# Feed-forward up tiles on the unnormalised input, with the norm's token factor applied behind PSUM

## The diff under test

Eight tiles of `x` times the norm's gain, without the token's factor, are split into high and low parts (`raw_hi`, `raw_lo`) right behind each residual addition, into memory that holds the queries, keys and pooling input of the attention before. All up tiles are products of these. Their token factor, copied from PSUM once (`spread_ffn`), is multiplied in by VectorE as each tile leaves PSUM, into the padded tile; ScalarE's last tap reads that. The splits of the last three chunks ahead of the feed-forward stand behind the residual additions, the modulation chunks stand behind the first two up tiles, and the loads of the first three up chunks come ahead of those of `ada`. The factor of the token commutes with the product over features, so that the result differs in rounding alone.

```diff
         pick = sb("pick", [P, 2])
         warm = sb("warm", [P, 1])
         kept = sb("kept", [P, KEPT])
+        gates_at = NCONST - KEPT + 12 * TOK + 4 * 272
+        with nc.sbuf_tensor("below_gates", [P, gates_at], F32):
+            with nc.sbuf_tensor("raw_pair", [P, 2, KT, TOK], F32R) as raw_pair:
+                raw_hi, raw_lo = raw_pair[:, 0], raw_pair[:, 1]
         arena = sb("arena", [P, 32768])
 
         def V(name, n=1, at=0):
...
 
             for h in range(2):
                 load(FFN + h, up, h)
+            for h in range(2):
+                load(FFN + 2 + h, up, 2 + h)
                 ada_load(ADA_EARLY + 4 + 2 * h)
                 ada_load(ADA_EARLY + 5 + 2 * h)
+            load(FFN + 4, down, 0)
             for q in range(1, NF):
-                ffn_loads(q)
+                if q > 1:
+                    ffn_loads(q)
                 n = ADA_EARLY + 8 + q - 1
                 if n < ADA - 8:
                     ada_load(n)
...
 
             load_sqrt()
             for k in range(KT):
-                split(W_OUT + k + AHEAD)
+                if k < 5:
+                    split(W_OUT + k + AHEAD)
                 act.wait_ge(S("x_added"), k + 1)
+                act.activation(raw_hi[:, k], xres[:, k], ACT.Copy, scale=V("norm_ffn_g", 1, k)).then_inc(S("norm_hi"), 1)
                 square(k, sq)
-
-            norm(1)
+                if k >= 5:
+                    split(W_OUT + k + AHEAD)
+
+            act.wait_ge(S("norm_ssq"), 2)
+            act.activation(rstd[:, 0:2], bank[7][:, 0:2], ACT.Sqrt, bias=V("eps"), scale=1.0 / D).then_inc(S("norm_std"), 1)
 
             act.wait_ge(S("pads_zero"), 2)
 
...
                 b = FFN + 3 * q - 1 if q else FFN
                 for h in range(2):
                     split(b + h + AHEAD, i, 12)
-                    act.wait_ge(chunk_used, b + h + 1 + 12 * i)
+                    act.wait_ge(S("up_scaled"), 2 * q + h + 1)
                     if q:
 
                         act.wait_ge(S("conv_done"), 2 * (q - 1) + h + 1 + 8 * i)
 
                         act.wait_ge(S(("silu", "ffn_act")[h]), q + 4 * i)
-                    act.activation(upad[:, h, 2:258], bank[h][:, 0:TOK], ACT.Copy)
-
-                    act.activation(cv[:, h], bank[h][:, 0:TOK], ACT.Identity, scale=column("conv_w", (2 * q + h) * 3 + 2, 24, i),
+
+                    act.activation(cv[:, h], upad[:, h, 2:258], ACT.Identity, scale=column("conv_w", (2 * q + h) * 3 + 2, 24, i),
                                    bias=column("conv_b", 2 * q + h, 8, i)).then_inc(S("up_taken"), 1)
                 act.wait_ge(S("conv_done"), 2 * q + 1 + 8 * i)
                 if q:
...
                     dve.tensor_tensor(x_lo[:, k], mixed[:, k], x_hi[:, k].bitcast(F32), ALU.subtract).then_inc(S("mixed_lo"), 1)
             split(BRANCH + 7 + AHEAD)
 
+            def raw_low(k):
+
+                dve.wait_ge(S("norm_hi"), KT + k + 1)
+                dve.scalar_tensor_tensor(raw_lo[:, k], xres[:, k], V("norm_ffn_g", 1, k), raw_hi[:, k].bitcast(F32), ALU.mult, ALU.subtract)\
+                   .then_inc(S("norm_lo"), 1)
+
             for k in range(KT):
-                split(W_OUT + k + AHEAD)
+                if k < 5:
+                    split(W_OUT + k + AHEAD)
                 dve.wait_ge(chunk_used, W_OUT + k + 1)
                 dve.tensor_tensor(xres[:, k], bank[k % 4][:, 0:TOK], xres[:, k], ALU.add).then_inc(S("x_added"), 1)
-            dve.memset(upad[:, :, 0:2], 0.0).then_inc(S("pads_zero"), 1)
+                if k:
+                    raw_low(k - 1)
+                if k == KT - 1:
+                    raw_low(k)
+                if k >= 5:
+                    split(W_OUT + k + AHEAD)
+            own.mark(dve.memset(upad[:, :, 0:2], 0.0))
             dve.wait_ge(S("x_added"), KT)
-            norm(1, V("norm_ffn_g", 8))
+            dve.wait_ge(S("norm_std"), 2)
+            dve.reciprocal(rstd[:, 0:2], rstd[:, 0:2]).then_inc(S("norm_column"), 1)
+            dve.wait_ge(S("norm_spread"), 1)
+            spread_ffn = mixb[:, 0]
+            own.after(dve.tensor_copy(spread_ffn, bank[7][:, TOK:2 * TOK]))
+            dve.sem_inc(S("pads_zero"), 1)
+            dve.sem_inc(S("norm_y"), KT)
 
 
             def ffn_step(q, i=0):
 
                 b = FFN + 3 * q - 1 if q else FFN
                 for h in range(2):
-                    dve.wait_ge(S("up_taken"), 2 * q + h + 1 + 8 * i)
-
-                    tap = [column("conv_w", (2 * q + h) * 3 + t, 24, i) for t in range(2)]
-                    own.mark(dve.scalar_tensor_tensor(cv[:, h], upad[:, h, 1:257], tap[1], cv[:, h], ALU.mult, ALU.add))
+                    dve.wait_ge(chunk_used, b + h + 1)
+                    dve.tensor_tensor(upad[:, h, 2:258], bank[h][:, 0:TOK], spread_ffn, ALU.mult).then_inc(S("up_scaled"), 1)
                     if (q, h) != (NF - 1, 1):
                         split(b + h + AHEAD, i, 12)
-                    own.wait()
+                    dve.wait_ge(S("up_taken"), 2 * q + h + 1 + 8 * i)
+
+                    tap = [column("conv_w", (2 * q + h) * 3 + t, 24, i) for t in range(2)]
+                    own.after(dve.scalar_tensor_tensor(cv[:, h], upad[:, h, 1:257], tap[1], cv[:, h], ALU.mult, ALU.add))
                     dve.scalar_tensor_tensor(cv[:, h], upad[:, h, 0:256], tap[0], cv[:, h], ALU.mult, ALU.add)\
                        .then_inc(S("conv_done"), 1)
                 if 0 < q < NF - 1:
...
                 reduce(W_OUT + k, bank[k % 4][:, 0:TOK])
                 if k >= 2:
                     sum_squares(1, k - 2, sq)
-            pe.wait_ge(S("x_added"), KT - 1)
+            pe.wait_ge(S("x_added"), KT - 2)
+            pe.wait_ge(lo_ready, FFN + 1)
+            for k in range(KT):
+                pe.wait_ge(S("norm_lo"), KT + k + 1)
+                c = slice(k * P, k * P + P)
+                m = three(bank[0][:, 0:TOK], w_hi[:, FFN % RING, c], w_lo[:, FFN % RING, c], raw_hi[:, k], raw_lo[:, k], k == 0, k == KT - 1)
+                if k in (3, 5):
+                    sum_squares(1, KT - 2 + (k == 5), sq)
+            m.then_inc(chunk_used, 1)
+            norm_spread(1, rstd)
+            reduce(FFN + 1, bank[1][:, 0:TOK], xh=raw_hi, xl=raw_lo)
+            pe.wait_ge(S("x_added"), KT)
             pe.wait_ge(S("c_wide"), KT + 1)
-            modulation(ADA_EARLY, ADA_EARLY + 2)
-            sum_squares(1, KT - 2, sq)
-            sum_squares(1, KT - 1, sq)
-            modulation(ADA_EARLY + 2, ADA_EARLY + 3)
-            norm_spread(1, rstd)
-            modulation(ADA_EARLY + 3, ADA_EARLY + 5)
-
-            reduce_fresh(FFN, "norm_lo", KT)
-            modulation(ADA_EARLY + 5, ADA_EARLY + 8)
+            modulation(ADA_EARLY, ADA_EARLY + 8)
 
             def ffn_step(q, i=0):
 
                 b = FFN + 3 * q - 1
                 for h in range(2):
-                    pe.wait_ge(S("up_taken"), 2 * q - 1 + h + 8 * i)
-                    reduce(b + h, bank[h][:, 0:TOK], i, 12)
+                    pe.wait_ge(S("up_scaled"), 2 * q - 1 + h)
+                    reduce(b + h, bank[h][:, 0:TOK], i, 12, xh=raw_hi, xl=raw_lo)
                 pe.wait_ge(S("ffn_lo"), q + 4 * i)
                 spread(b + 2, bank[4:8], f_hi[:, :], f_lo[:, :], q == 1, False, i, 12)
 
```

More of the change, by code:

```diff
@@ L289, in build @@
         upool = tiles(A(4 * 272), 4, 272)
+        assert A.at == gates_at
         gates = tiles(A(16 * TOK), 16)
@@ L1263, in ffn_step @@
                 for h in range(2):
+                    dve.wait_ge(chunk_used, b + h + 1)
+                    dve.tensor_tensor(upad[:, h, 2:258], bank[h][:, 0:TOK], spread_ffn, ALU.mult).then_inc(S("up_scaled"), 1)
+                    if (q, h) != (NF - 1, 1):
+                        split(b + h + AHEAD, i, 12)
                     dve.wait_ge(S("up_taken"), 2 * q + h + 1 + 8 * i)
                     tap = [column("conv_w", (2 * q + h) * 3 + t, 24, i) for t in range(2)]
-                    own.mark(dve.scalar_tensor_tensor(cv[:, h], upad[:, h, 1:257], tap[1], cv[:, h], ALU.mult, ALU.add))
-                    if (q, h) != (NF - 1, 1):
-                        split(b + h + AHEAD, i, 12)
-                    own.wait()
+                    own.after(dve.scalar_tensor_tensor(cv[:, h], upad[:, h, 1:257], tap[1], cv[:, h], ALU.mult, ALU.add))
                     dve.scalar_tensor_tensor(cv[:, h], upad[:, h, 0:256], tap[0], cv[:, h], ALU.mult, ALU.add)\
```

## The computation

```python
def hybrid_layer(x, ...):
    ...
    x = x + mixed @ w_out

    h2 = rmsnorm(x, norm_ffn_g)
    up = causal_depthwise_conv(h2 @ w_up, conv_w, conv_b)     # three taps over the tokens
    gate, val = jnp.split(up, 2, axis=-1)
    return x + (jax.nn.silu(gate) * val) @ w_down

def rmsnorm(x, g):
    y = x * lax.rsqrt(jnp.mean(x * x, axis=-1, keepdims=True) + EPS)
    return y * g
```

## Where the time went without the edit

| what | us |
|---|---|
| time, median of 3 runs | 681.93 (676.78 to 694.12) |
| time of the profiled execution | 682.08 |
| its span, slowest core (5) | 680.2 |
| spans of the eight cores | 669.0 to 680.2 |
| TensorE busy | 565.6 (83%) |
| VectorE busy | 430.7 (63%) |
| ScalarE busy | 311.1 (46%) |
| DMA | 149.07 MB, mean 219 GB/s |
| chain that ended last: TensorE, DMA, VectorE | 65%, 16%, 10% |

### One profiled run, no edit

How to read it: one execution, slowest core, us unless ns; L and a number is a source line. 1 busy time by engine, 2 the same in 40 slices (tenths; PEclk the granted TensorE clock), 3 DMA queues, 4 the chain that set the end, 5 groups by cost and what they waited for, 6 DMA issues and landing times.

```text
span 680.2 us, 14161 instructions; the slowest of 8 cores (669.0 to 680.2 us)
## 1 busy us (share of the span) xinstructions
PE 565.6 (83%) x5810; PEld 500.8 (74%) x5810; DVE 430.7 (63%) x801; ACT 311.1 (46%) x614; POOL 102.4 (15%) x143
## 2 busy tenths in 40 slices
PE   6799999999998999999999999999888873233333
PEld 5699989999885999999999996898778742000001
DVE  3444888886745778886888758565533226964444
ACT  4555444477534666665666654566523412200001
POOL 0007810000000000000000001000592004233330
PEclk9899999999997999999999999989989878555555
DMA  8983468584593677776779951556554414999994
GB/s 224 302 237 109 152 196 268 170 293 132 192 307 116 219 247 246 249 246 219 239 237 295 306 164 62 195 187 217 160 171 173 187 64 136 324 339 328 344 333 180
DMA packets 35777, 149.07 MB, mean 219 GB/s; under 512 B 4096, under 2 KB 4608, under 8 KB 30464
## 3 DMA queue, kind: packets, MB, share of 16 engines
q1 hardware_dynamic: 30528, 112.89, 51.0%
q0 software_dynamic: 4608, 33.56, 14.6%
q10 hardware_dynamic: 576, 1.71, 0.8%
HBM read 148.01 MB, written 0.13 MB: 218 GB/s over the span
## 4 chain that ended last, share of the span: by engine, by line
PE 65%; DMA 16%; DVE 10%; issue 5%; ACT 3%; SPq 0%; POOL 0%; DVEq 0%; POOLq 0%; ACTq 0%
PE bank L1737 15%; PE bank L1738 15%; PE bank L1739 15%; DMA arena<-in_uv,arena 10%; DMA raw<-in_w_in 4%; PE bank L2219 4%; DMA raw<-in_w_up 2%; PE bank L2044 2%; ACT w_hi L645 1%; DVE w_lo L1045 1%; PE bank L2384 1%; PE bank L1777 1%; PE bank L2341 1%; PE bank L1787 1%; PE bank L2301 1%
## 5 line engine op out<-in xcount | busy, mean ns | idle before, releaser
L1737 PE MATMUL bank<-x_pair,w_hi 128*128 128x256 f32 x800 | 233.4, 292 | 12.3 <-ACT arena L724 5.0
L1738 PE MATMUL bank<-x_pair,w_hi 128*128 128x256 f32 x800 | 227.8, 285 | 0.0
L1739 PE MATMUL bank<-x_pair,w_lo 128*128 128x256 f32 x800 | 227.6, 285 | 0.0
L1045 DVE TENSOR_TENSOR w_lo<-raw,w_hi 128x1024 fp32r<-128x1024 f32 x122 | 151.4, 1241 | 61.4 <-ACT w_hi L645 60.9
L1737 PEld LDWEIGHTS bank<-x_pair,w_hi 128*128 128x128 f32 x800 | 154.9, 194 | 21.6 <-issue 9.2
L1738 PEld LDWEIGHTS bank<-x_pair,w_hi 128*128 128x128 f32 x800 | 154.9, 194 | 0.1
L1739 PEld LDWEIGHTS bank<-x_pair,w_lo 128*128 128x128 f32 x800 | 154.8, 194 | 0.0
L645 ACT ACTIVATE w_hi<-raw 128x1024 fp32r<-128x1024 f32 x122 | 128.4, 1053 | 22.3 <-DMA raw<-in_w_in 13.1
L2384 PE MATMUL bank<-arena 128*32 128x256 f32 x256 | 34.4, 634 | 72.9 <-DVE arena L1604 72.9
L2384 PEld LDWEIGHTS bank<-arena 128*32 128x32 f32 x256 | 6.7, 142 | 100.0 <-DVE arena L1604 99.7
L1596 DVE SCALAR_TENSOR_TENSOR arena<-arena 128x1024 f32<-128x1024 f32 x32 | 39.3, 1228 | 41.9 <-DMA arena<-in_uv,arena 41.8
(11 more groups left out here) (349 smaller groups left out, 828.1 us busy)
## 6 DMA issues: line engine op xcount, KB each, us to landing
raw<-in_w_in SPq DMA_DIRECT2D x54, 512.0 KB, 5.2
arena<-in_ada SPq DMA_DIRECT2D x48, 512.0 KB, 6.6
raw<-in_w_up SPq DMA_DIRECT2D x44, 512.0 KB, 5.8
raw<-in_w_down SPq DMA_DIRECT2D x22, 512.0 KB, 5.8
spare<-in_w_q SPq DMA_DIRECT2D x5, 1024.0 KB, 6.4
raw<-in_w_branch SPq DMA_DIRECT2D x8, 512.0 KB, 7.2
raw<-in_w_out SPq DMA_DIRECT2D x8, 512.0 KB, 5.5
spare<-in_w_out SPq DMA_DIRECT2D x8, 512.0 KB, 4.4
```

Source lines behind the costliest of these rows:

```text
L1045: dve.tensor_tensor(w_lo[:, s], raw[:, s], w_hi[:, s].bitcast(F32), ALU.subtract).then_inc(lo_ready, 1)
L1737: pe.matmul(o, w, xh, start=start, stop=False, skip_group_check=True)
L1738: pe.matmul(o, w, xl, start=False, stop=False, skip_group_check=True)
L1739: return pe.matmul(o, wl, xh, start=False, stop=stop_, skip_group_check=True)
```

## Measured

The kernel now needs 0.79% less time.

The kernel after takes 673.97 us (median of 6 runs) against 679.52 us for the kernel before (6 runs): ratio 0.9921, 95% interval 0.9899 to 0.9943, or 5.4 us with an interval of 3.9 to 6.9. The profiled execution took 672.19 us, with spans of 661.8 to 670.4 us by core.

The account below looks back on a forecast made before the run. The prediction took TensorE to bound the feed-forward steps; seam work of 11.7 to 12.2 us in place of 19.8 gains about 8 us, lasting to the end, giving 673 us, about 1.3% faster, range 666 to 680.

Parts of the forecast that it names:

- the two first up tiles no longer wait for the norm: Seam ahead of step 1: both tiles start on raw sums when the w_out tiles end, gaining about 8 us.
- TensorE bounds the feed-forward: Feed-forward steps, 232 to 300 us: TensorE busy all 68.00 us at granted clock 1.00, 8.6 us a step.
- the added scaling on VectorE fits below it: Each feed-forward step: two multiplications add 0.85 us, making VectorE about 7.9 us, under TensorE's 8.6.
- The wait of 3.8 us for the last square: Seam before: TensorE idles 3.81 us because the last tile's addition stands behind a weight split on VectorE.
- No new wait for data: Loads for step 1: reordering brings its tiles earlier, so no new data wait was expected.
- the sum of the seam: TensorE between w_out and step 1: remaining work of 11.7 to 12.2 us replaces 19.8, a gain of about 8.
- Modulation: TensorE's seam work: eight chunks at about 0.6 us, 4.9 us together; a shorter one could make the gain 9.
- The sums and the spreading of the factor: TensorE's seam work for the norm's sums and spreading its factor: some 1 us.
- the two up tiles: TensorE's seam work on the first two up tiles: 5.8 to 6.3 us.
- The two tiles start on the raw sums as soon as the w_out tiles end: Start of the seam: the change frees the up tiles, which began at 212.74 us while w_out ended about 201.1.

## Afterwards

### Why the prediction was right in time and too large in its term

The main cause of the gain is not, as the prediction had it, that the two first up tiles no longer wait for the norm. It is that the last residual addition no longer stands behind a weight split on VectorE. With only the splits of the last three chunks moved behind the additions and the loads reordered, and the norm as before, the kernel ran 4.3 us faster than before (ratio 0.9937), of the 5.4 us of the full change (0.9921). The seam, from the sum of squares behind the last w_out tile to the first up tile of step 1, fell from 17.9 to 13.7 us (mean of the eight cores), against 14.0 with the full change. With those tiles' product on the unnormalised input (the raw product) alone the seam was 16.8 us, and with the raw product and the reordered loads 16.9. The 1.1 us between 4.3 and 5.4 lie within the two intervals; from the first branch product to the end of the feed-forward the two kernels take 256.6 and 256.8 us.

The split that held the addition waited in turn for the load of its chunk. On core 5 before, ScalarE's half waits 1.93 us for it, VectorE's half follows at 204.87, and the addition starts at 206.01:

```profile
203.78 1.06 ACT L645 ACTIVATE w_hi<-raw 128x1024 fp32r<-128x1024 f32 x1 [1.93 <-DMA raw<-in_w_up]
204.87 1.22 DVE L1045 TENSOR_TENSOR w_lo<-raw,w_hi 128x1024 fp32r<-128x1024 f32 x1 [3.46 <-ACT w_hi L645]
```

- TensorE bounds the feed-forward, and the added scaling on VectorE fits below it: right. VectorE's busy time rose from 54.02 to 60.47 us of 68, which is 7.7 us a step for the 7.9 forecast, and TensorE stayed busy throughout.
- The wait of 3.8 us for the last square, behind an addition held by a split: read rightly, and it is the main cause. That the split was itself late for want of its load the prediction did not name. With the three splits moved behind the additions and nothing else, the last addition started 0.2 us after the w_out tiles instead of 3.9 and the seam was 14.1 us; with the loads reordered and nothing else, 2.4 and 15.5 us. The Trainium skill, "TensorE: Matmul & The Clock Gate", section "Architectural detail: the array is 16× 32×32, not 1× 128×128", calls the queues of ScalarE and VectorE strict FIFO, and the traces agree: the addition runs behind the split where it is issued behind it (206.01 against 204.87 us before) and ahead of it where it is issued first (196.52 against 198.37).
- No new wait for data: right. Nothing in the seam after waits for a load.
- The step that failed is the sum of the seam, 11.7 to 12.2 us in place of 19.8, "a gain of about 8". The seam lost 3.9 us, for three reasons. The 19.8 us are those of core 5, the longest of eight cores whose mean is 17.9. The sum held work alone, but the change leaves two waits (0.61 us for the last square, 0.86 for the reciprocal, which the moved split now delays). And on four cores the second up tile then runs at the lower clock, which costs 1.5 us (14.7 against 13.2). With the same work put in another order, so that TensorE waits for nothing, the seam was 11.4 us at a clock of 1.00 on every core: the work was sized well in sum, the waits were left out.
- Two terms of that sum missed in opposite directions. Modulation was too large: 3.6 us for the eight chunks, where 4.9 had been worked out from three chunks of before. The sums and the spreading of the factor were too small: 11.4 less 3.6 and some 5.8 for the two up tiles leaves about 2 us, where some 1 had been put.
- "The two tiles start on the raw sums as soon as the w_out tiles end" is what the trace shows, 0.36 us behind. But what the raw product hides it also lengthens: its high part enters the ring of addition, ScalarE, split and next addition, which takes 3.39 us a tile in place of 3.0, more than the 3.32 of TensorE's tiles, so that the additions never catch up with it. So the last addition still lags by 2.5 us after the change, where it is 0.2 without the raw product, and by 5.2 us with the splits left ahead of the additions.

The time, 673.97 us for a forecast of 673, is nearer than this sum deserves, and that is luck. The 673 were 8 to 9 us off the 681.93 of the first three runs of before; over six runs before is at 679.52. The gain of 5.4 us is two thirds of the forecast.

### What to carry to other kernels

When an engine waits at a seam, look first at what stands in the queue of the engine that releases it: here a reorder of three splits and a few loads gave 4.3 of the 5.4 us, without the rewritten product. Before adding work to a chain that two engines pass back and forth, add up the ring per tile and compare it with the pace of the engine it feeds. Sum a seam with its waits, and over all cores; the slowest core's seam was the longest here (19.8 us), not the typical one (17.9).

### What the runs showed of the hardware that was not expected

Short waits of TensorE can cost more than their length. After the change every core had the same two waits (0.6 and 0.9 us), and half of the cores then ran at a granted clock of 0.57 for 4 us while the other half stayed at 1.00, with seams of 14.7 and 13.2 us. Where TensorE was fed without a gap, and with one wait of 0.8 us ahead of the up tiles (the three splits moved and the loads reordered, norm as before), the clock stayed at 1.00 on all eight. The length of a wait does not decide it alone: with the loads reordered and nothing else, a wait of 1.26 us was followed by the lower clock on two cores and not on the other six, and what sets them apart stays open. The Trainium skill, "TensorE: Matmul & The Clock Gate", section "What's actually happening", names two states, 1.2 GHz when idle and 2.4 GHz when busy. The traces of the seam show these two levels, though the lower one here came after two short waits, with TensorE busy 4.61 of the 6.00 us ahead of it.

A gain in a stage that ends the same way on all cores need not appear in the time: from the end of the feed-forward to the end of the kernel the cores of one execution differ by 5 to 10 us (263.6 to 270.1 us after, 261.9 to 271.6 in the kernel whose TensorE does not wait in the seam), and the slowest of eight sets the time.
